# Two experts' results kept on chip, and up-products in halves, in a one-core mixture-of-experts block

## The chip, the core and the metric

The kernel runs on one core of a Trainium2 chip. The metric is the device time of one execution in microseconds (us). TensorE (PE) multiplies, VectorE (DVE) and ScalarE (ACT) move and combine tiles, GpSimd (POOL) issues the indirect transfers, and SyncE (SP) issues nearly all plain transfers. All transfers of the core share 16 DMA engines. TensorE's clock is either 2.4 GHz (shown as a granted clock of 1.00) or 1.2 GHz (0.50).

## What is computed

One residual block over 512 frames of 1024 values with 16 meta tokens ahead: two mixers (attention and pooling) are added to the stream, and then a mixture of experts. Only the last part matters here:

```python
def hierarchical_moe(x2, w_group, b_group, w_router, b_router, w1, w3, w2):
    # top-1 group of 4, then the top-2 of its 8 experts; combine holds the gates
    ...
    for g in range(N_EXPERT_GROUPS):
        h1 = jnp.einsum('td,edf->tef', x2, w1[g])
        h3 = jnp.einsum('td,edf->tef', x2, w3[g])
        hh = jax.nn.silu(h1) * h3 * combine[:, g, :, None]
        y = y + jnp.einsum('tef,efd->td', hh, w2[g])
    return y
...
        h = h + y_ffn.reshape(B, L, D_MODEL)
    return h[:, N_META:]
```

There are 32 experts. Each has 3 MB of float32 weights: w1 and w3 (1024x256, "up") and w2 (256x1024, "down"). Each token uses two experts, so 1024 token-expert pairs are spread over 32 experts.

## The kernel before

Each engine has its own instruction stream, written out by hand, and the streams meet at semaphores. Up to about 400 us the block computes the mixers, the routing table `idx` (which token row each expert slot takes, and where its result goes) and the gates. Experts are then handled one after the other, 64 slots each (`CAP`). A second pass over all experts exists for the case that an expert has more than 64 tokens; it lies in `If(fullest > CAP)` on every engine, behind a register load of `cmaxi`.

- **Weights.** SP's `load_expert` (lines 475 to 483) sends two 1 MB transfers for the up weights (`w13`, the profile calls it `w`) and one of 1 MB for the down weights (`w2s`). There are six slots (`RING`). A slot's `w` may be overwritten when `up2_done` says that the up-products of the expert six before are done, its `w2s` after `dn_done`. SP works in order: a wait holds up every later issue.
- **Rows in.** POOL gathers an expert's 64 tokens into `xg` (line 579), three buffers deep; PE turns them (line 1564), ACT copies the result to `xT` (line 878).
- **Up and down.** PE's loop `round_` does, for expert e: all 16 up-products of e+1 (`up_products`, line 1581), the transpose of `hh` of e (line 1595), the turn of the rows of e+2, and the down-products of e (line 1605). Each float32 product appears twice in the profile, so 16 show as x32. ACT's sigmoid (line 882) and three DVE operations (lines 1249 to 1253) make `hh` from the up-products; DVE copies its transpose to `hhT` (line 1255).
- **Rows out.** ACT copies the result to `ye` (line 895, 128x512 because the two halves of 64 rows of 1024 lie one under the other), and POOL scatters it to the DRAM buffer `y_rows` (line 592): two rows of 1024 values for each token, one for each of its experts.
- **The end.** POOL waits until all scatters have landed, loads `cmaxi` (line 628) and writes `landed_flag` (line 641). On it SP loads `y_rows` back into `yfin`, 8 transfers of 512 KB (line 524), DVE adds both results of a token block to `h2` (lines 1283 and 1285, 128x1024 each, 4 blocks), and SP writes each block out (line 528).

Of the kernel before, what the change touches and what calls it, by code (L numbers as in the profile page):

```python
# [20 lines left out]
F32 = mybir.dt.float32  # L21
# [7 lines left out]
P = 128  # L29
# [29 lines left out]
MOVES = [len(range(b, EXPERTS, ROWS)) for b in range(ROWS)]  # L59
BRANCH_K = (4, 5, 6, 7, 0, 1, 2, 3)  # L60
# [8 lines left out]
C_END = C_FOLD + NG + EXPERTS  # L69
# [4 lines left out]
def constants():  # L74
# [16 lines left out]
    c[:, C_FOLD:C_END] = i[:, None] % (P // 2) == np.arange(NG + EXPERTS)[None, :]  # L91
# [26 lines left out]
def program(nc, x, meta_tokens, norm_mix_g, w_in, b_forget, q_norm_g, k_norm_g, w_up_attn, w_pool,  # L118
# [29 lines left out]
    fold = cst[:, C_FOLD:C_END]  # L148
# [161 lines left out]
    yfin = sb("yfin", [P, NT, 2, D], 87.75)  # L310

# [7 lines left out]
    wf_zero, ld_wf = sem("wf_zero"), sem("ld_wf")  # L319
# [9 lines left out]
    ld_up = [sem(f"ld_up{s}") for s in range(RING)]  # L329
# [41 lines left out]
    flat_ok, lgT_zero, lg_ev, folded = (sem(n) for n in ("flat_ok", "lgT_zero", "lg_ev", "folded"))  # L371
    ge_in, ge_out, pe_in, pe_out = (sem(n) for n in ("ge_in", "ge_out", "pe_in", "pe_out"))
    ch_ok, before_done, cnt_done, cnt_ok = (sem(n) for n in ("ch_ok", "before_done", "cnt_done", "cnt_ok"))
    tab_in, weights_in, tab_done, tab_ok = (sem(n) for n in ("tab_in", "weights_in", "tab_done", "tab_ok"))
    xg_zero = sem("xg_zero")
# [6 lines left out]
    yf_ok = sem("yf_ok")  # L382
    passed = sem("passed")
# [16 lines left out]
    with nc.Block() as block:  # L400
# [3 lines left out]
        def _(sp):  # L404
# [7 lines left out]
            sp.wait_ge(wf_zero, 1)  # L412
# [35 lines left out]
            sp.dma_start(nfb_flat, nf_pairs[0:1, :].to_broadcast([P, 2 * L])).then_inc(ld_nfb, 16)  # L448
            with sp.Fori(1, PAIRS) as p:
# [8 lines left out]
            for q in range(4):  # L458
# [6 lines left out]
                if q == 0:  # L465
                    sp.dma_start(land_e[0][:, :, :], wout[:, :, 0:512]).then_inc(ld_e[0], 16)
# [8 lines left out]
            def load_expert(e, s, used=None):  # L475
# [3 lines left out]
                sp.dma_start(w13[s][:, 0, :, :], w1e[bass.ds(e, 1)].rearrange("o p h f -> p (o h) f")).then_inc(ld_up[s], 16)  # L479
                sp.dma_start(w13[s][:, 1, :, :], w3e[bass.ds(e, 1)].rearrange("o p h f -> p (o h) f")).then_inc(ld_up[s], 16)  # L480
# [30 lines left out]
            with sp.If(fullest > CAP):  # L511
                with sp.Fori(1, BLOCKS) as blk:
# [7 lines left out]
            sp.wait_ge(all_landed, 1)  # L520
# [5 lines left out]
            for i in range(NT):  # L526
                sp.wait_ge(yf_ok, i + 1)
                sp.dma_start(out_rows[i], h2[:, i, :]).then_inc(st_out, 16)
            sp.wait_ge(st_out, 16 * NT)
# [3 lines left out]
        def _(pool):  # L533
            pool.memset(wf[:, :, :], 0.0).then_inc(wf_zero, 1)
# [80 lines left out]


            pool.wait_ge(tab_ok, 1)
            pool.wait_ge(xg_zero, 1)
            for s in range(ROWS):
                gather(s, s, s + 1)  # L620
            round_(0, 0, first=True)
# [1030 lines left out]
```

## Time and profile before

| | us |
|---|---|
| median of 3 runs | 685.78 (684.74 to 685.99) |
| profiled execution, its own time | 682.47 |
| span of the profiled execution | 680.6 |
| PE busy in the span | 588.3 (86%) |
| mean DMA rate over the span | 223 GB/s |
| DMA rate from 430 to 637 us | 407 to 408 GB/s |

The profile is of one execution. Its span runs from the first to the last recorded work; 1.9 us of the execution lie outside it. The profiled execution is 3.3 us faster than the median of the runs shown.

The profile page gives busy time for each engine, the span in 40 slices, the transfer queues, the chain of work that ended last and the costliest groups of instructions. Further views used below are the timeline (instructions in order of time), the windows (busy time, clock and DMA share in stretches) and the view of one tile with the time from a transfer's issue to its landing. "idle before <- X" on a row names what the engine waited for last.

### The profile page before, as it was taken

To read this page: it belongs to the slowest core of one execution; us is meant where nothing else is said; L and a number is where in the kernel's file an instruction comes from. 1 tells how busy PE (TensorE), PEld (TensorE's weight loads), DVE (VectorE), ACT (ScalarE), POOL (GpSimd) and SP (SyncE) were. 2 spreads that over 40 slices of the span, in tenths; PEclk is the share of its full clock that TensorE was granted. 3 is DMA by queue.
4 is the path that set the end of the run, shared out by engine and by line. 5 is a ranking of instruction groups with operands and counts; after the bars stand their busy time and mean duration, and the time that the engine had idled before them with its cause. 6 is when DMAs were issued, how large, how long until landed. Compare 5 with 4: busy or idle time off the path is not lost. (4 is left out here: it accounts for less than half of the span.)

```text
span 680.6 us, 9233 instructions
## 1 busy us (share of the span) xinstructions
PE 588.3 (86%) x3400; PEld 405.9 (60%) x3400; DVE 261.2 (38%) x564; ACT 211.0 (31%) x387; POOL 93.0 (14%) x149
## 2 busy tenths in 40 slices
PE   2699999999999999999999966999999878787840
PEld 1685888866767676678888644555554444444420
DVE  3723433366666666577732660111111111111105
ACT  5431432413444444455414521222212111212110
POOL 3100000000000000000000021343333232322220
PEclk9699999999999999989999977999999898989885
DMA  7781300012312155111398677999999999999819
GB/s 259 194 266 48 137 0 0 1 56 35 82 56 85 59 93 185 62 62 62 127 388 319 239 298 271 352 406 406 407 407 408 408 407 407 408 406 408 324 48 353
DMA packets 59499, 152.08 MB, mean 223 GB/s; under 512 B 9752, under 2 KB 22552, under 8 KB 59472
## 3 DMA queue, kind: packets, MB, share of 16 engines
q1 hardware_dynamic: 53776, 141.23, 56.7%
q0 software_dynamic: 5120, 8.41, 3.4%
q10 hardware_dynamic: 576, 2.10, 0.8%
q8 instruction: 15, 0.25, 0.1%
q14 instruction: 12, 0.10, 0.0%
HBM read 147.49 MB, written 12.60 MB: 235 GB/s over the span
## 5 line engine op out<-in xcount | busy, mean ns | idle before, releaser
L1581 PE MATMUL ps<-w,xT 128*64 128x256 f32 x1024 | 125.1, 400 | 27.7 <-DMA w<-in_w 26.2
L1581 PEld LDWEIGHTS ps<-w,xT 128*64 128x64 f32 x1024 | 80.8, 144 | 81.8 <-issue 37.3
L1255 DVE COPY hhT<-ps 128x128 f32<-128x128 f32 x32 | 9.3, 292 | 196.9 <-PE ps L1595 196.9
L1605 PE MATMUL ps<-w2s,hhT 128*64 128x512 f32 x256 | 62.0, 605 | 0.8 <-DVE hhT L1255 0.8
L882 ACT ACTIVATE ex<-ps 128x128 f32<-128x128 f32 x32 | 8.9, 278 | 130.3 <-PE ps L1581 130.3
L579 POOL DMA_INDIRECT xg<-hn_rows,ixg x32 | 33.7, 1052 | 25.4 <-POOL ixg L576 25.4
L592 POOL DMA_INDIRECT y_rows<-ye,ixs x32 | 32.8, 1025 | 26.7 <-POOL ixs L589 25.5
L547 POOL COPY vN<-raw 128x512 f32 (+1 forms) x4 | 2.5, 617 | 229.8 <-PE ps L1468 117.9
L895 ACT ACTIVATE ye<-ps 128x512 f32<-128x512 f32 x32 | 19.1, 597 | 43.5 <-PE ps L1605 43.5
L1564 PE MATMUL ps<-cst,xg 128*128 128x128 f32 x128 | 22.3, 298 | 10.9 <-DMA xg<-hn_rows,ixg 10.9
L878 ACT ACTIVATE xT<-ps 128x512 f32<-128x512 f32 x32 | 19.1, 598 | 36.4 <-PE ps L1564 36.4
L1605 PEld LDWEIGHTS ps<-w2s,hhT 128*64 128x64 f32 x256 | 15.6, 136 | 23.1 <-issue 18.7
L752 ACT ACTIVATE probs<-sc,nmx 128x144 f32<-128x144 f32 (+3 forms) x32 | 18.1, 568 | 36.0 <-DVE nmx L1043 36.0
L1295 PE MATMUL ps<-hnT_hi,sta0hi 128*128 128x512 f32 x64 | 28.2, 441 | 0.0
L1295 PE MATMUL ps<-hnT_hi,sta1hi 128*128 128x512 f32 x64 | 26.3, 411 | 0.0
L1564 PEld LDWEIGHTS ps<-cst,xg 128*128 128x128 f32 x128 | 18.1, 208 | 13.1 <-DMA xg<-hn_rows,ixg 12.7
L1295 PE MATMUL ps<-mov0hi,hnT_hi 128*128 128x512 f32 x64 | 25.4, 397 | 0.0
L1295 PE MATMUL ps<-mov0hi,hnT_lo 128*128 128x512 f32 x64 | 25.3, 395 | 0.0
L1295 PE MATMUL ps<-hnT_hi,sta1lo 128*128 128x512 f32 x64 | 25.3, 395 | 0.0
L1295 PE MATMUL ps<-hnT_lo,sta1hi 128*128 128x512 f32 x64 | 25.3, 395 | 0.0
L1295 PE MATMUL ps<-mov0lo,hnT_hi 128*128 128x512 f32 x64 | 25.3, 395 | 0.0
L1295 PE MATMUL ps<-hnT_hi,sta0lo 128*128 128x512 f32 x64 | 25.3, 395 | 0.0
(273 smaller groups left out, 1142.8 us busy)
## 6 DMA issues: line engine op xcount, KB each, us to landing
w<-in_w SPq DMA_DIRECT2D x64, 1024.0 KB, 18.3
w2s<-in_w SPq DMA_DIRECT2D x32, 1024.0 KB, 20.2
land_b<-in_w_in SPq DMA_DIRECT2D x4, 2048.0 KB, 18.6
land_s<-in_w_in SPq DMA_DIRECT2D x8, 1024.0 KB, 10.2
land_e<-in_w_out SPq DMA_DIRECT2D x2, 2048.0 KB, 9.0
yfin<-y_rows SPq DMA_DIRECT2D x8, 512.0 KB, 7.2
nfb<-nf_rows SPq DMA_DIRECT2D x4, 528.0 KB, 4.2
xin<-in_x SPq DMA_DIRECT2D x4, 512.0 KB, 6.5
```

The costliest lines, as they stand in the source:

```text
L547: pool.tensor_copy(vN[:, :, :], raw[:, CV, :, cols])
L579: pool.indirect_dma_start(out=xg[b][:, :], out_offset=None, in_=hn2_rows, in_offset=bass.IndirectOffsetOnAxis(ap=ixg[b][:, 0:1], axis=0), ...
L592: pool.indirect_dma_start(out=y_rows, out_offset=bass.IndirectOffsetOnAxis(ap=ixs[b][:, 0:1], axis=0), in_=ye[b][:, :], in_offset=None, bo ...
L752: last = act.activation(probs[:, i % 2, a, 0:w], sc[:, a, 0:w], ACT.Exp, bias=nmx[:, a:a + 1], accum_out=rs[:, i % 2, a:a + 1])
L878: act.activation(xT[b][:, :], ps[b][:, :], ACT.Copy).then_inc(t_ev, 1)
L882: act.activation(ex[b][:, :], ps[2 + b][:, 0:P], ACT.Sigmoid).then_inc(e2_done, 1)
L895: act.activation(ye[s % ROWS][:, :], ps[6 + b][:, :], ACT.Copy).then_inc(y_ev, 1)
L1255: dve.tensor_copy(hhT[b][:, :], ps[4 + b][:, 0:P]).then_inc(ht_ev, 1)
L1295: last = mm(dst, held[u], moved[v], start=first and n == 0, stop=final and n == 2)
L1564: last = tp(ps[b][:, P * c:P * (c + 1)], xr[:, c, :], ident)
L1581: last = mm(ps[2 + b][CAP * fh:CAP * (fh + 1), 0:2 * P].rearrange("p (w f) -> p w f", w=2), held, w13[s][:, :, h, k:k + P], start=c == 0 a ...
L1605: last = mm(ps[6 + b][CAP * dh:CAP * (dh + 1), :], hhT[b][:, CAP * j:CAP * (j + 1)], w2s[s][:, j, 512 * dh:512 * (dh + 1)], start=j == 0, ...
```

## The change

- **Loads.** `load_expert` sends the up weights in four transfers of 512 KB: first the half h=0 of w1 and w3, then h=1. Each half of a slot has its own semaphore. The bytes are the same.
- **Up-products in halves.** `up_half(..., h)` does the 8 products of one half. In `round_`, half 0 of expert e+1 comes ahead of the transpose of e, and half 1 after the down-products of e. ACT's sigmoid of e+1 moves behind the copy `ye` of e.
- **Last two experts.** The results of experts 30 and 31 are not scattered. ACT copies them to `yl..hi` (fp32r), DVE writes the remainder to `yl..lo`, and PE adds them to eight PSUM banks that hold all 512 tokens, through one-hot matrices `put` that DVE builds before expert 0. Afterwards PE adds the second row of each token (`yfin[:, i, 1]`) by a product with the identity, and DVE adds the first row and the PSUM banks to `h2`.
- **The end.** SP loads `yfin` as soon as the scatters of experts 0 to 29 have landed; POOL's flag is used only in the branch for more than 64 tokens. The last token block is written out in two transfers.
- **Zeros.** Since 30 and 31 leave their rows of `y_rows` unwritten, SP first writes zeros to all of `y_rows` (8 transfers of 512 KB) behind the first load of `nfb`, from a tile that POOL clears.

```diff
             def load_expert(e, s, used=None):
...
-                sp.dma_start(w13[s][:, 0, :, :], w1e[bass.ds(e, 1)].rearrange("o p h f -> p (o h) f")).then_inc(ld_up[s], 16)
-                sp.dma_start(w13[s][:, 1, :, :], w3e[bass.ds(e, 1)].rearrange("o p h f -> p (o h) f")).then_inc(ld_up[s], 16)
+                for h in range(2):
+                    for w, we in enumerate((w1e, w3e)):
+                        sp.dma_start(w13[s][:, w, h:h + 1, :], we[bass.ds(e, 1), :, h, :].rearrange("o p f -> p o f")).then_inc(ld_up[s][h], 16)
...
-            sp.wait_ge(all_landed, 1)
+                sp.wait_ge(all_landed, 1)
+            for b in range(ROWS):
+                sp.wait_ge(sca[b], 16 * MOVED)
...
+            sp.wait_ge(zeroed, 2)
+            for a in range(2 * SEQ // P):
+                sp.dma_start(y_rows[2 * P * a:2 * P * (a + 1), :].rearrange("(p h) d -> p (h d)", h=2),
+                             zero_rows[:, :]).then_inc(st_zero, 16)
...
+            link(dve.tensor_copy(left_row[:, :], idx[:, 0, ROUNDS * RING:EXPERTS]))
+            for s in range(LEFT):
+                for i in range(NT):
+                    ins = ts(put[s][:, P * i:P * (i + 1)], cst[:, C_TOK:C_END], float(2 * P * i), left_row[:, s:s + 1],
+                             ALU.add, ALU.is_equal)
...
-                    if left > 1:
-                        sigmoid(e0 + (s + 1), 1 - b)
                     if left > 2:
                         x_ev(e0 + (s + 2), b)
...
                     act.activation(ye[s % ROWS][:, :], ps[6 + b][:, :], ACT.Copy).then_inc(y_ev, 1)
+                    if left > 1:
+                        sigmoid(e0 + (s + 1), 1 - b)
...
+            with dve.If(fullest < CAP + 1):
+                step = Chain(dve, chain_y)
+                first_result(0, step)
+                for i in range(NT):
+                    if i < NT - 1:
+                        first_result(i + 1, step)
+                    dve.wait_ge(sum_done, i + 1)
+                    for dh in range(2):
+                        half = h2[:, i, 512 * dh:512 * (dh + 1)]
+                        tt(half, half, ps[SUM_BANKS[i][dh]][:, :], ALU.add).then_inc(yf_ok, 1)
...
                     if left > 1:
-                        up_products((s + 1) % RING, 1 - b, e0 + (s + 1), loaded((s + 1) % RING, r if s < RING - 1 else r + 1, blk))
+                        up_half(*up_next, 0)
...
                     last.then_inc(dn_done, 1)
+                    if left > 1:
+                        up_half(*up_next, 1)
...
+            with pe.If(fullest < CAP + 1):
+                for i in range(NT):
+                    pe.wait_ge(ld_y[i][1], 16)
+                    for dh in range(2):
+                        last = mm(ps[SUM_BANKS[i][dh]][:, :], ident, yfin[:, i, 1, 512 * dh:512 * (dh + 1)],
+                                  start=False, stop=True)
+                    last.then_inc(sum_done, 1)
```

PE in the first round, from the turned rows of expert 1 to the down-products of expert 1. `w_N` is the slot of expert N, `w2s_200` and `w2s_201` the down weights of experts 0 and 1. Before:

```order
L1581 MATMUL ps<-w_1_195,xT_175 64x256 x16
L1595 MATMUL ps<-cst,hh_179 128x128
L1564 MATMUL ps<-cst,xg_173 128x128 x4
L1605 MATMUL ps<-w2s_200,hhT_181 64x512 x4
L1581 MATMUL ps<-w_2_196,xT_174 64x256 x16
```

Now:

```order
L1647 MATMUL ps<-w_1_195,xT_175 64x256 x8
L1667 MATMUL ps<-cst,hh_179 128x128
L1630 MATMUL ps<-cst,xg_173 128x128 x4
L1677 MATMUL ps<-w2s_200,hhT_181 64x512 x4
L1647 MATMUL ps<-w_1_195,xT_175 64x256 x8
L1647 MATMUL ps<-w_2_196,xT_174 64x256 x8
```

The down-products of expert 0 (`w2s_200`) stand 8 products earlier, and half of the up-products of expert 1 stands behind them.

PE at the end, from the last two experts on. `w_1`, `w2s_200` and `w2s_201` are now the up weights of expert 31 and the down weights of 30 and 31. Before:

```order
L1581 MATMUL ps<-w_1_195,xT_175 64x256 x16
L1595 MATMUL ps<-cst,hh_179 128x128
L1605 MATMUL ps<-w2s_200,hhT_181 64x512 x4
L1595 MATMUL ps<-cst,hh_180 128x128
L1605 MATMUL ps<-w2s_201,hhT_182 64x512 x4
```

Now:

```order
L1690 TENSOR_LOAD cmaxi
...
L1695 MATMUL ps<-cst,hh_179 128x128
L1701 MATMUL ps<-w2s_200,hhT_181 64x512 x4
L1647 MATMUL ps<-w_1_195,xT_175 64x256 x16
L1708 MATMUL ps<-yl0hi,put_209 128x512 x5
L1708 MATMUL ps<-yl0lo,put_209 128x512 x5
L1695 MATMUL ps<-cst,hh_180 128x128
L1701 MATMUL ps<-w2s_201,hhT_182 64x512 x4
...
L1708 MATMUL ps<-yl1hi,put_210 128x512 x7
```

The down-products of 30 stand ahead of the up-products of 31, and 10 of the 32 additions stand between these and expert 31's transpose; the other 22 follow its down-products.

DVE at the end, the additions to `h2` (`h_134`), with what each waits for. Before:

```order
L1283 TENSOR_TENSOR h_134<-h_134,yfin 128x1024 [waits ld_y2_0]
L1285 TENSOR_TENSOR h_134<-h_134,yfin 128x1024 [waits ld_y2_1,chain_v]
L1283 TENSOR_TENSOR h_134<-h_134,yfin 128x1024 [waits ld_y3_0]
L1285 TENSOR_TENSOR h_134<-h_134,yfin 128x1024 [waits ld_y3_1,chain_v]
```

Now:

```order
L1314 TENSOR_TENSOR h_134<-h_134,yfin 128x1024 [waits ld_y2_0]
L1351 TENSOR_TENSOR h_134<-h_134,ps 128x512 [waits sum_done,chain_y]
L1351 TENSOR_TENSOR h_134<-h_134,ps 128x512
L1314 TENSOR_TENSOR h_134<-h_134,yfin 128x1024 [waits ld_y3_0]
L1351 TENSOR_TENSOR h_134<-h_134,ps 128x512 [waits sum_done,chain_y]
```

The second row of each token no longer comes to DVE from `yfin` but from PSUM, in two pieces of 512, after PE has signalled `sum_done`.

## Rows read from the trace of the kernel before

**Rows 1.** Page, part 2: DMA share in 40 slices of 17 us, in tenths.
```profile
DMA  7781300012312155111398677999999999999819
```

**Rows 2.** Windows: stretch; busy PE, PEld, DVE, ACT, POOL; clock, DMA share, GB/s.
```profile
520.00:637.00 117.00, 92.55 (x626) 52.65 (x622) 14.03 (x56) 20.08 (x43) 34.45 (x56) 0.96 1.03 407
640.00:650.00 10.00, 10.00 (x71) 6.01 (x69) 0.99 (x4) 1.47 (x3) 1.18 (x2) 0.87 0.37 150
```

**Rows 3.** Timeline of the last three experts: start, us, engine, line, what.
```profile
639.09 1.45 PE L1581 MATMUL ps<-w,xT 128*64 128x256 f32 x6 [2.17 <-DMA w<-in_w]
...
646.97 3.67 PE L1581 MATMUL ps<-w,xT 128*64 128x256 f32 x32
...
648.90 1.00 POOL L592 DMA_INDIRECT y_rows<-ye,ixs  x1 [0.82 <-POOL ixs L589]
...
651.71 0.29 DVE L1253 TENSOR_TENSOR hh<-hh,ps 128x128 f32<-128x128 f32 x1
...
653.15 0.33 PE L1595 MATMUL ps<-cst,hh 128*128 128x128 f32 x1
...
653.86 1.94 PE L1605 MATMUL ps<-w2s,hhT 128*64 128x512 f32 x8 [0.38 <-DVE hhT L1255]
```

**Rows 4.** Chain of waits, in order of time: start, us, what.
```profile
660.04 0.50 POOLq L628
...
660.89 0.46 issue
...
664.97 10.20 DMA yfin<-y_rows
...
675.26 1.23 DVE h L1285
```

**Rows 5.** Timeline of the end: the loads of yfin and the first addition.
```profile
661.48 4.22 SPq L524 DMA_DIRECT2D yfin<-y_rows  x8
664.80 1.23 DVE L1283 TENSOR_TENSOR h<-h,yfin 128x1024 f32<-128x1024 f32 x1 [10.99 <-DMA yfin<-y_rows]
```

**Rows 6.** Timeline of the first experts.
```profile
419.74 0.35 DVE L1252 SCALAR_TENSOR_TENSOR hh<-ps,gcol,ex 128x128 f32<-128x128 f32 x1 [11.76 <-ACT ex L882]
...
420.75 3.67 PE L1581 MATMUL ps<-w,xT 128*64 128x256 f32 x32 [0.69 <-ACT xT L878]
...
425.09 1.94 PE L1605 MATMUL ps<-w2s,hhT 128*64 128x512 f32 x8
...
427.07 0.37 SPq L483 DMA_DIRECT2D w2s<-in_w  x1
```

**Rows 7.** Windows of 1 us among the first experts.
```profile
426.00:427.00 1.00, 1.00 (x8) 0.43 (x6) 0.00 (x0) 0.00 (x0) 0.00 (x0) 1.00 0.35 139
427.00:428.00 1.00, 1.00 (x14) 0.64 (x11) 0.00 (x0) 0.60 (x1) 0.16 (x1) 1.00 0.05 20
```

**Rows 8.** Tile w2s from 630 us on: expert 31's down weights, issued at 630.25.
```profile
DMA to landing us min/median/max: 19.1/19.1/19.1
```

**Rows 9.** Timeline: fp32r products of 512 columns, and four full float32 ones.
```profile
351.94 0.39 PE L1295 MATMUL ps<-mov1lo,mgT_hi 128*128 128x512 f32 x1
...
352.17 0.39 PE L1295 MATMUL ps<-mov1hi,mgT_lo 128*128 128x512 f32 x1
...
393.01 3.68 PE L1497 MATMUL ps<-cst 128*128 128x512 f32 x8
```

**Rows 10.** Groups by line, 375 to 431 us: DVE adding from PSUM; mean in ns.
```profile
L1119 DVE TENSOR_TENSOR h<-h,ps 128x512 f32<-128x512 f32 x4 | 2.7, 687 | 5.9 <-PE ps L1295 5.8
```

**Rows 11.** Tile out: the four writes of the result, 512 KB each.
```profile
DMA to landing us min/median/max: 3.7/5.9/8.8
```

**Rows 12.** Windows of the end, where all transfers are of 512 KB.
```profile
672.00:674.00 2.00, 0.00 (x0) 0.00 (x0) 1.72 (x3) 0.00 (x0) 0.00 (x0) 0.50 0.97 375
674.00:676.00 2.00, 0.00 (x0) 0.00 (x0) 1.77 (x2) 0.00 (x0) 0.00 (x0) 0.50 1.03 422
```

**Rows 13.** Page, part 5: the gathers.
```profile
L579 POOL DMA_INDIRECT xg<-hn_rows,ixg x32 | 33.7, 1052 | 25.4 <-POOL ixg L576 25.4
```

More of the change, by code:

```diff
@@ L68 @@
 C_FOLD = C_HALF + 1
[L69 removed]
+C_TOK = C_FOLD + NG + EXPERTS
+C_END = C_TOK + P
 NB = len(WINDOWS)
@@ L310, in program @@
     yfin = sb("yfin", [P, NT, 2, D], 87.75)
+    zero_rows = sb("zero_rows", [P, D], 66)
+    left_row = held("left_row", [P, LEFT])
+    place_at = (17, 56)
+    put = [sb(f"put{s}", [P, SEQ], place_at[s], F32R) for s in range(LEFT)]
+    yl = [[sb(f"yl{s}{n}", [P, 512], 135.75 + 4 * s + 2 * h, F32R) for h, n in enumerate(("hi", "lo"))]
+          for s in range(LEFT)]
     ps = [nc.alloc_psum_tensor(f"ps{b}", [P, 512], F32) for b in range(8)]
@@ L328, in program @@
     ld_gf = sem("ld_gf")
-    ld_up = [sem(f"ld_up{s}") for s in range(RING)]
+    ld_up = [[sem(f"ld_up{s}{h}") for h in range(2)] for s in range(RING)]
     ld_dn = [sem(f"ld_dn{s}") for s in range(RING)]
@@ L623, in _ @@
                 round_(r, r * RING)
-            last_rounds(0, 0)
-            for b in range(ROWS):
-                pool.wait_ge(sca[b], 16 * MOVES[b])
+            last_round(0, 0)
             pool.wait_ge(cnt_ok, 1)
@@ new lines, in add_left @@
+            def add_left(s, n, i, dh, first=False, last=False):
+                rows = slice(CAP * dh, CAP * (dh + 1))
+                return mm(ps[SUM_BANKS[i][dh]][:, :], put[s][rows, P * i:P * (i + 1)], yl[s][n][rows, :],
+                          start=first, stop=last)
+            down_left(0)
+            up_products(1, 1, EXPERTS - 1, 16 * LOADS[1])
+            pe.wait_ge(put_ok, 1)
+            pe.wait_ge(left_lo, 1)
+            free = [(i, dh) for i in range(NT) for dh in range(2) if SUM_BANKS[i][dh] not in (3, 5, 7)]
@@ new lines, in _ @@
+            for n in range(2):
+                for i, dh in free:
+                    add_left(0, n, i, dh, first=n == 0)
+            down_left(1)
+            for i, dh in ((2, 1), (3, 0)):
+                for n in range(2):
+                    add_left(0, n, i, dh, first=n == 0)
+            pe.wait_ge(left_hi, LEFT)
+            for i, dh in free + [(2, 1), (3, 0)]:
+                add_left(1, 0, i, dh)
+            pe.wait_ge(left_lo, LEFT)
+            for s in range(LEFT):
+                for n in range(2):
+                    add_left(s, n, 3, 1, first=s == 0 and n == 0)
@@ L1618, in _ @@
+            for i in range(NT):
+                for dh in range(2):
+                    if (i, dh) != (3, 1):
+                        add_left(1, 1, i, dh)
             with pe.If(fullest > CAP):
+                for i in range(NT):
+                    for dh in range(2):
+                        ins = add_left(1, 1, i, dh, last=True)
+                ins.then_inc(left_used, 1)
                 with pe.Fori(1, BLOCKS) as blk:
```

144 lines of the change are left out of this document (96 added, 48 removed).

## The prediction, made before the changed kernel had run

> **What bounds the kernel now.** I read the views in this order: the page's slices, windows by stage, the timeline of the last experts, the chain of waits, and then the first experts. The slices show the transfer engines full from slice 26 (about 430 us) to slice 37 [rows 1]. In the windows the rate there is 407 GB/s at a share of 1.03, while PE is busy for 92.55 of 117 us [rows 2]: in this stage the weights set the pace, and a faster order on PE gives nothing. From 640 to 650 us it is the other way round: PE is busy for all 10 us and the transfers are at 0.37 [rows 2]. So the weight stream hands over to PE at expert 30, whose up-products are the last work that waits for weights (2.17 us until 639.09) [rows 3]. From there PE goes on to the down-products of expert 31, which end at 653.86 + 1.94 = 655.8 [rows 3]. Behind it lies a serial tail: copy, scatter, POOL's register load and flag (660.04 to 661.35), SP's loads from 661.48, the last of which lands at 664.97 + 10.20 = 675.2, DVE's last addition until 676.5, and the last write [rows 4, 5]. The span ends at 680.6, so 24.8 us pass after the last product.
>
> **Change at the first experts.** After routing the stream is not yet full. From 426 to 428 us the share is 0.35 and then 0.05 [rows 7]: 0.65 + 0.95 = 1.6 us are idle. They end when SP may reload the down weights of slot 0, at 427.07, right after the first down-products (425.09, and the next product starts 1.8 us later) [rows 6]. These products now stand half an up-product earlier, 3.67 / 2 = 1.8 us. The next up weights still wait for the whole of expert 1's up-products, whose end does not move; the 1 MB of down weights (2.6 us at 407 GB/s) covers the time until then. What is late next is only the stream itself. I count 1.7 us gained, between 0 (if PE is held elsewhere) and 2. All later landings move by as much, since the stream stays full. DVE's nine operations for `put` come before its first work on an expert, where it sits idle for 11.76 us [rows 6]. At some 0.3 us each (the 128x128 operation of [rows 3] takes 0.29) they are 2.7 us and cost nothing; without that idle time they would delay expert 0 by these 2.7 us.
>
> **Zeros.** 4 MB written behind the first `nfb` take about 10 us at 407 GB/s. They fall into slices 5 to 8, of which three read 0 [rows 1], and the next load that SP issues there comes much later, so I take 0; above zero only if a later load had to queue, at most these 10 us.
>
> **Steady stage.** Bytes are the same. ACT's sigmoid moves behind the copy of the result, but that copy is made while PE does the second half (1.8 us), and DVE's work is covered by the next first half. As the stage waits for weights, 0 with bounds of 0 on both sides, apart from the rival on small transfers below.
>
> **Last experts.** The four 512 KB transfers of expert 30 end when its second transfer did, now 639.09 - 1.7 = 637.4. Its first half has landed 1 MB earlier, at 634.8. Now step by step with the durations of [rows 3]: first half 1.83, transpose and turn 0.8, down-products of 29 1.9 (end 639.3), second half 1.83 (641.1). `hh` follows 1.4 us after the up-products (650.64 to 652.0 in the rows), 642.5; PE's new register load hides under this (POOL's takes 0.5, its whole line some 0.75 [rows 4]). Transpose to down-products is 0.7, down-products 1.9: 645.1. Up-products of 31 take 3.67: 648.8; its weights were there by 646.97 before, so by 645.3 now.
>
> Ten additions come next. An fp32r product of 512 columns starts 0.23 us after the one ahead of it [rows 9], so 2.3 us, until 651.1; `hh` of 31 is ready at 650.2 beside them, so they add 0.9 us to the path. Transpose and down-products 0.7 + 1.9: 653.7, two us ahead of 655.8. The down weights of 31 landed at 649.35 before [rows 8], no bound. PE's ten additions could take half that, or more if the 64-row form is slower; the trace has no product over 64 rows, and I take the full-width row and keep 0.11 and 0.3 us as ends: 32 times these is 3.5 to 9.6 us, 7.2 in my sum. The lower end is from the up-products: they come at 3.67 / 32 = 0.115 us each for 256 columns [rows 3], while the full float32 ones take 3.68 / 8 = 0.46 for 512, so 0.23 for 256 [rows 9]; those over half of the columns run two side by side. If halves of the rows did too, the first block would be summed before DVE's 658.9, DVE would be done 2.1 us earlier, and the sum would give 675.6. The Trainium skill (TensorEngine Tiling (Array Packing), Tiling Modes and Theoretical Speedup) says that products over at most 64 rows can run two at a time. By it the additions would cost half and the time would be that of the lower end, 675.6 in place of 677.7; the trace shows it for columns, and no run here yet for rows.
>
> **The new end.** After 653.7: ACT's copy and DVE's remainder of expert 31, 0.7 each, until 655.1. PE meanwhile does four additions of 30 and the seven first parts of 31 (until 656.2), then eleven more (658.7), then a branch over the overflow block. POOL's comparable jump shows 0.46 us [rows 4]: 659.2. The identity products are full float32, 3.68 / 4 = 0.92 us each [rows 9], two for each block of tokens: the first block is summed at 661.0, the last at 666.5.
>
> DVE, from 655.1, needs 1.3 us for its own register load and branch, then two additions of 1.23 us (till 658.9), and waits for 661.0. From there on it is DVE that is late: eight additions of 0.69 from PSUM [rows 10] and two of 1.23 are 8.0, with some gaps 8.3: 669.3. The last half block is 256 KB; the last write of 512 KB landed in 3.7 us [rows 11], less 0.6 for the missing half: 3.1, and 0.1 more for the end. Span 672.5.
>
> Is `yfin` there in time? The down-products of 29 end 7.7 us earlier than before, at 639.3; POOL's scatter follows 1.9 us later as before (646.97 to 648.90 [rows 3]), and even with some 6 us to land, SP starts at about 647.5 in place of 661.48. The last load landed 13.7 us after the first was issued [rows 4, 5], so 661.2 now, ahead of its use at about 663. If the scatter took 10 us longer, DVE would wait; short of 2 us it costs nothing. POOL's scatters of 30 and 31 and its flag leave the path altogether.
>
> **Sum.** 680.6 - 672.5 = 8.1 us: 1.7 from the first experts, 0.4 more from the new order before the last down-products, and 24.8 - 18.8 = 6.0 from the tail. The execution's own 682.47 becomes 674.4. The profiled execution is 3.3 us faster than the median shown; taking the 8.1 off the median gives 677.7.
>
> **Rivals.** (a) **Small transfers are slower: the result is slower than before.** 64 more transfers in a stage that is bound by them. Where only 512 KB transfers run, two windows show 375 and 422 GB/s [rows 12]. At 375, the 207 us from 430 to 637 grow by 407/375 - 1 = 8.5%, 17.7 us: 695.4. It decides from 8.1 / 207 = 3.9% on, that is below 392 GB/s. Against it: the share in the 375 window is 0.97, a window with a gap, and 422 is faster than 407. The Trainium skill (DMA: Bandwidth & Descriptors, Rules for kernel authors) asks for transfers of 1 MiB and more for full bandwidth, which speaks against this split; the 422 GB/s do not agree with a loss at this size. 6%.
> (b) **PE runs at 1.2 GHz in the end.** If the clock fell after expert 31's up-products and stayed low, everything of PE after 648.8 would double: additions 14.4, identity products 14.7, transpose and down-products 5, branch 0.5, so 683.4, then 1.4 of DVE and 3.2 to land: 688, which is 7.4 us slower, 693.2. Waits of PE there are short, and the same waits before show 0.87 for 640 to 650 including the low start [rows 2]. 2%. A smaller form is likely enough: PE waits for 30's first half and starts it cold, as it did at 639.09; that costs some 1.7 us: 679.4. 20%.
> (c) **The new end eats more of the gain.** Jumps of PE and DVE over long blocks stall for 1 us more each, the start is cold, and the first experts give nothing: 8.1 - 1 - 1.7 - 1.7 = 3.7 us, 682.1. For it: none of these jumps is on the path now. 12%.
> (d) **The change is not in effect** because an expert has over 64 tokens: then the old path runs. The page counts 32 gathers [rows 13], one for each expert, so only one pass. 0%.
>
> **How the numbers follow.** Forecast 677.7 with 60%, its own range 675 to 679.4 (side-by-side additions and a quicker end below, cold start above). With (b), small form, and (c) 92% lie faster; of (c) I give 3 points to no change. Slower: (a) and (b) without the mild forms, 7%. The range of 8 in 10 is 674.5 to 682.3: below it lie 5%, above it some 12%. A measurement of this kernel can tell about 0.2% (1.4 us) from no change. Faster 0.90, same 0.03, slower 0.07.
>
> **What would show it.** Right: the share at 426 to 428 us near 1; the last weights some 1.7 us earlier; PE's first half of expert 30 at about 635; `yfin` loads from about 647; DVE's additions from PSUM back to back from about 661. Wrong: a rate under 400 GB/s from 430 to 637; PE at 0.50 after 650; a long idle stretch of DVE behind its register load; or a load of `land_s` or `nfb` held up by the zeros.

## The result, and the profile after

| | before | after |
|---|---|---|
| median, us (4 runs each) | 685.88 (684.74 to 686.05) | 676.91 (676.21 to 677.66) |
| ratio | | 0.9875 (95% interval 0.986 to 0.9891) |
| profiled execution, its own time | 682.47 | 677.01 |
| span | 680.6 | 675.1 |

The change makes the kernel 1.25% faster. The medians fall by 9.0 us, but the two profiled executions only by 5.5. So the trace before stood 3.4 us under its median, and the one after stands at its own. How each step came out is read from the traces, not from the median.

The page of the changed kernel, the same slices as in [rows 1]:

```profile
DMA  7792640012412155112399576999999999999963
```

The fifth and the sixth slice read 6 and 4 where they read 3 and 0: these are the zeros. The two behind them are still at 0, so the queue runs empty again before the next load. Its windows of the stage that waits for weights, and of the first experts, which answer to [rows 2, 7]:

```profile
426.00:427.00 1.00, 1.00 (x14) 0.65 (x10) 0.64 (x2) 0.13 (x1) 1.00 (x2) 1.00 0.92 381
427.00:428.00 1.00, 1.00 (x11) 0.61 (x7) 0.17 (x1) 0.00 (x0) 0.20 (x2) 1.00 1.06 426
430.00:520.00 90.00, 86.70 (x632) 48.20 (x630) 14.04 (x56) 20.59 (x42) 34.36 (x56) 1.00 1.03 407
520.00:630.00 110.00, 88.90 (x593) 47.95 (x591) 13.04 (x52) 19.33 (x40) 31.91 (x52) 0.94 1.03 407
...
657.00:659.00 2.00, 0.00 (x0) 0.00 (x0) 0.64 (x1) 0.00 (x0) 0.00 (x0) 0.89 1.04 410
659.00:665.00 6.00, 4.37 (x5) 1.85 (x6) 0.49 (x1) 0.00 (x0) 0.00 (x0) 0.50 0.10 36
```

The hole at 426 to 428 us is gone (0.92 and 1.06 for 0.35 and 0.05). The rate of the stage is 407 GB/s as it was, though two of three megabytes now come in transfers of 512 KB. The last two rows show the new end: from 657 to 659 us PE does nothing, and from 659 to 665 it runs at a granted clock of 0.50 (1.2 GHz).

PE's timeline of the last experts, after; it answers to [rows 3]:

```profile
419.52 1.95 PE L1647 MATMUL ps<-w,xT 128*64 128x256 f32 x16 [0.69 <-ACT xT L910]
...
633.63 2.71 PE L1647 MATMUL ps<-w,xT 128*64 128x256 f32 x16 [2.16 <-DMA w<-in_w]
...
643.32 1.94 PE L1701 MATMUL ps<-w2s,hhT 128*64 128x512 f32 x8 [0.38 <-DVE hhT L1299]
...
648.64 0.96 PE L1708 MATMUL ps<-yl0hi,put 64*128 64x512 f32 x5
649.21 1.08 PE L1708 MATMUL ps<-yl0lo,put 64*128 64x512 f32 x5
...
650.93 1.94 PE L1701 MATMUL ps<-w2s,hhT 128*64 128x512 f32 x8 [0.38 <-DVE hhT L1299]
```

The ten additions of expert 30's result take 1.65 us from first start to last end (648.64 to 650.29). That is 0.165 us each, where I had taken 0.23. They run in pairs: of two later ones, one on each half of the rows, the row is as long (0.40 us) as that of a single one (0.39):

```profile
653.13 0.40 PE L1708 MATMUL ps<-yl0lo,put 64*128 64x512 f32 x2
654.59 0.39 PE L1708 MATMUL ps<-yl1lo,put 64*128 64x512 f32 x1
```

The last down-products end at 650.93 + 1.94 = 652.87.

The chain of waits at its end, after (before: [rows 4]):

```profile
650.93 1.94 PE ps L1701 x8
653.56 2.61 PE ps L1708 x16
656.17 4.46 issue
660.63 3.79 PE ps L1755 x4
```

"issue" is time in which PE waits for nothing that the profile shows. It lies between the last addition (line 1708) and the first product with the identity (line 1755). What stands there in the code is the branch over the block for an expert with over 64 tokens. DVE's timeline of the same end (before: [rows 5]):

```profile
655.15 2.48 DVE L1314 TENSOR_TENSOR h<-h,yfin 128x1024 f32<-128x1024 f32 x2 [0.92 <-issue]
664.51 1.28 DVE L1351 TENSOR_TENSOR h<-h,ps 128x512 f32<-128x512 f32 x2 [6.87 <-PE ps L1755]
...
669.42 2.48 DVE L1351 TENSOR_TENSOR h<-h,ps 128x512 f32<-128x512 f32 x4
```

DVE waits 6.87 us for PE's first identity products. From the last down-products to the end of the span it takes 675.1 - 652.87 = 22.2 us, where I forecast 18.8.

### The profile page after: what moved, and what is told of

Read it like the earlier page. It is cut to its first block, busy times and chain, and to the rows that moved or that the text cites. A ratio compares the mean times of both kernels' runs of the same rounds, so it can differ in the third digit from the quotient of the medians.

```text
span 675.1 us, 9481 instructions
## 1 busy us (share of the span) xinstructions
PE 602.6 (89%) x3448; PEld 409.3 (61%) x3448; DVE 264.5 (39%) x579; ACT 211.1 (31%) x387; POOL 91.3 (14%) x145
## 4 chain that ended last, share of the span: by engine, by line
PE 62%; DMA 20%; DVE 5%; issue 5%; SPq 3%; ACT 3%; POOL 1%; POOLq 0%; DVEq 0%; ACTq 0%
PE ps L1361 38%; DMA w<-in_w 10%; DMA xg<-hn_rows,ixg 9%; PE ps L1677 4%; PE ps L1647 3%; PE ps L1534 3%; SPq L499 2%; PE ps L1462 2%; PE ps L1478 2%; PE ps L1630 2%; DMA xin<-in_x 1%; PE ps L1417 1%; ACT probs L784 1%; PE ps L1708 1%; ACT ye L925 1%
## 5 line engine op out<-in xcount | busy, mean ns | idle before, releaser
L1647 PE MATMUL ps<-w,xT 128*64 128x256 f32 x1024 | 127.0, 399 | 24.4 <-DMA w<-in_w 22.9
L1647 PEld LDWEIGHTS ps<-w,xT 128*64 128x64 f32 x1024 | 77.0, 143 | 80.7 <-issue 38.5
L1296 DVE SCALAR_TENSOR_TENSOR hh<-ps,gcol,ex 128x128 f32<-128x128 f32 x32 | 11.2, 350 | 141.0 <-ACT ex L914 141.0
L1677 PE MATMUL ps<-w2s,hhT 128*64 128x512 f32 x240 | 58.6, 609 | 0.0
L623 POOL DMA_INDIRECT y_rows<-ye,ixs x30 | 30.8, 1026 | 25.2 <-POOL ixs L620 24.1
L1361 PE MATMUL ps<-hnT_lo,sta0hi 128*128 128x512 f32 x64 | 25.2, 394 | 0.0
## 6 DMA issues: line engine op xcount, KB each, us to landing
land_b<-in_w_in SPq DMA_DIRECT2D x4, 2048.0 KB, 18.9
```

The lines of the kernel that those rows point to most:

```text
L623: pool.indirect_dma_start(out=y_rows, out_offset=bass.IndirectOffsetOnAxis(ap=ixs[b][:, 0:1], axis=0), in_=ye[b][:, :], in_offset=None, bo ...
L1361: last = mm(dst, held[u], moved[v], start=first and n == 0, stop=final and n == 2)
L1647: last = mm(ps[2 + b][CAP * fh:CAP * (fh + 1), 0:2 * P].rearrange("p (w f) -> p w f", w=2), held, w13[s][:, :, h, k:k + P], start=c == 0 a ...
L1677: last = mm(ps[6 + b][CAP * dh:CAP * (dh + 1), :], hhT[b][:, CAP * j:CAP * (j + 1)], w2s[s][:, j, 512 * dh:512 * (dh + 1)], start=j == 0, ...
```

## Experiments

Since the front of the program varies (last section), spans are compared from the start of expert 1's up-products, called S below: 419.52 for the changed kernel, 420.75 before [rows 6]. Over all fourteen traces S lies between 419.09 and 423.11.

**1. PE's usual case ahead of the block it jumps over.** The theory: jumping over a long block costs PE the 4.46 us.

```diff
+            with pe.If(fullest < CAP + 1):
+                ... (the identity products)
             with pe.If(fullest > CAP):
                 ... (additions once more, second pass)
-            with pe.If(fullest < CAP + 1):
-                ...
```

> PE's block for the usual case (the identity products) stands ahead of its overflow block, so that PE need not jump over the latter before them; the overflow block follows. Nothing else differs from the changed kernel. Theory 1 (the 4.46 us in which PE idles from 656.17 to 660.63 are its jump over the long overflow block, and the clock of 0.50 behind it comes from that idling): the gap shrinks to under 1 us, the first identity products run at full clock (1.8 us for a block of tokens instead of 3.8), DVE's first addition from PSUM moves from 664.5 to about 658.4, right behind its two additions from yfin, and the time falls by some 6 us to about 670.8. Rival (the gap is a wait for yfin or for the transfers, which are busy until about 660): the gap stays where it is, 676.9 within 1 us.

Measured: 674.15 us (670.24 to 675.78), ratio 0.9848 (0.9811 to 0.9885). PE's timeline of this variant:

```profile
657.67 1.11 PE L1708 MATMUL ps<-yl1lo,put 64*128 64x512 f32 x6
658.70 7.13 PE L1738 MATMUL ps<-yfin,cst 128*128 128x512 f32 x16
```

and DVE's:

```profile
657.77 2.49 DVE L1314 TENSOR_TENSOR h<-h,yfin 128x1024 f32<-128x1024 f32 x2 [0.93 <-issue]
660.79 1.28 DVE L1351 TENSOR_TENSOR h<-h,ps 128x512 f32<-128x512 f32 x2 [0.54 <-PE ps L1738]
```

The stretch is gone, the sixteen products take 7.13 us for 9.47, and DVE waits 0.54 us for 6.87. From the last addition's end to the span's end it is 672.4 - 658.78 = 13.6 us, against 675.1 - 656.17 = 18.9. From S (422.06) to the end it is 250.4 us, where the changed kernel takes 255.6. The time itself fell less than I expected (674.15, and not 670.8): S came 2.5 us later in this trace, and the interval of the ratio still meets that of the changed kernel.

**2. The same jump, made short.** PE's part of the second pass is left out of the block. It is not run for these inputs (with others the result would be wrong), and PE jumps all the same.

```diff
             with pe.If(fullest > CAP):
                 for i in range(NT): ...
-                with pe.Fori(1, BLOCKS) as blk:
-                    ...
             with pe.If(fullest < CAP + 1):
```

> The changed kernel with PE's part of the second pass left out of its block for an expert with too many tokens (that part is not run for these inputs; with others the result would be wrong). The block keeps its few waits, so PE still jumps over it, but only a few instructions far. Theory 1 (the length jumped over, so fetching instructions from far away, makes the stretch): the idle 4.46 us ahead of the identity products fall below 1.5 us, and the clock stays at 1.00 or 0.90; span 4 to 5 us less behind the end of the last additions. Rival A (any branch not foreseen costs the same, long or short): the stretch stays at 4 us or more. Rival B (a wait for the loaded results that the trace does not name): it stays at 4 us too, but then the variant with the block ahead could not have started at once, as it did.

Measured, one execution: 673.75 us. PE's timeline of it:

```profile
658.13 1.11 PE L1708 MATMUL ps<-yl1lo,put 64*128 64x512 f32 x6
659.17 7.36 PE L1743 MATMUL ps<-yfin,cst 128*128 128x512 f32 x16
```

No stretch, with the branch still there: the end takes 671.9 - 659.24 = 12.7 us, 6.2 less than the changed kernel's 18.9 and more than the 4 to 5 expected, since the products behind it run at full clock too (7.36 us for 9.47). The 0.9 us by which experiment 1's end is longer lie behind DVE's last addition (4.2 us to the end of the span, and 3.2 here). So it is the length of what is jumped over that makes the stretch, not the branch and not a wait for the data.

The Trainium skill (Runtime: NRT & Kernel Launch, Instruction fetch mechanics) says that a taken branch whose target is not in the instruction window has to fetch it before work goes on. The three traces agree: 4.46 us over the long block, none over the short one or with the usual case ahead.

The traces also hold transfers of the kind "instruction". In the changed kernel one of 16 KB runs from 657.84 to 658.91 us, inside the stretch (656.17 to 660.63), beside two of 8 KB. The stretch stands in six traces (this one and experiments 3, 6, 9, 10 and 11; 4.42 to 4.70 us). In each, such a transfer of 16 KB begins 1.6 to 1.8 us after the stretch does and ends 1.6 to 1.8 us ahead of PE's next product. In experiments 1 and 2 it comes as well (from 660.54 and from 661.10), but while PE works. The trace does not name the engine that it serves, and what fills the rest of the stretch stays open.

**3. The changed kernel again, on another chip.**

> The changed kernel as it is, on the chip of its variants. Both theories: 0.9875 of the kernel before, as measured first, so about 675 to 677 us where before takes 684 to 686; PE's line with the identity products again begins with an idle stretch of over 4 us that nothing in the trace ends, and the granted clock falls to 0.50 behind it. If the stretch is missing or much shorter in this second trace, it was an accident of one execution and not the jump.

Measured: 678.53 us (678.16 to 679.7) beside 683.39 (681.79 to 685.97), ratio 0.993 (0.9912 to 0.9948). PE's row:

```profile
662.76 8.82 PE L1755 MATMUL ps<-yfin,cst 128*128 128x512 f32 x16 [4.53 <-issue]
```

The stretch is there again, and the sixteen products behind it take 8.82 us (9.47 in the first trace). The gain, though, is 4.9 us here and not 9.0, and the two intervals do not meet; I expected 0.9875. The traces, from S on, are nearer to this second ratio (below).

**4. Both engines' usual case ahead.** As 1, and DVE's two blocks change places too.

> The usual-case block of PE and that of DVE both stand ahead of their blocks for an expert with too many tokens. With PE's block ahead, DVE works without a pause from the end of the last additions on. Theory 1 (a long jump costs an engine time to fetch its instructions, so DVE's jump costs what its idle row shows, 0.9 us in all with the register load): DVE's pause ahead of its first addition of a result falls from 0.93 to 0.5 us, so 0.3 to 0.5 us less than the variant with PE's block alone, some 5.5 us of the end less than the changed kernel: 0.983 to 0.986 of the kernel before. Rival: a jump of DVE costs nothing and the 0.93 us are the register load: no difference from the variant with PE's block alone.

Measured: 673.8 us (671.23 to 676.01), ratio 0.9859 (0.9835 to 0.9883). DVE's timeline:

```profile
655.10 2.49 DVE L1314 TENSOR_TENSOR h<-h,yfin 128x1024 f32<-128x1024 f32 x2 [0.33 <-issue]
658.71 1.29 DVE L1325 TENSOR_TENSOR h<-h,ps 128x512 f32<-128x512 f32 x2 [1.12 <-PE ps L1738]
```

DVE's pause falls from 0.93 to 0.33, so its jump does cost 0.6 us. But DVE then waits 1.12 us for PE where it waited 0.54: 0.58 of the 0.60 are lost again. The saving of 0.3 to 0.5 us is not there. The changed kernel took 678.53 us on this chip (experiment 3), so both blocks ahead are worth 4.7 us, and the intervals of the two ratios do not meet.

**5. POOL takes two of DVE's additions.**

```diff
+            with pool.If(fullest < CAP + 1):
+                for i in (2, 3):
+                    pool.wait_ge(ld_y[i][0], 16)
+                    pool.tensor_tensor(h2[:, i, :], h2[:, i, :], yfin[:, i, 0, :], ALU.add).then_inc(ld_y[i][0], 1)
```

> As the variant with both blocks ahead, and POOL adds the first results of token blocks 2 and 3 to h, which takes two additions of 1.25 us off DVE. From the trace of the variant with PE's block ahead: DVE worked from 657.8 to 668.2 us without a pause, 8 additions of 0.62 and 4 of 1.24; PE's last identity product ended at 665.8. Theory (DVE bounds the end once PE's jump is gone): PE's products bound it instead, the last addition ends some 1.2 us after them, so 1.0 to 1.3 us less. Rival: POOL shares the way to the memory with DVE or its own additions are late (it waits for the loads of 3.6 to 10.5 us landing, and takes 2.3 us each): the end is the same or up to 2 us later.

Measured: 671.79 us (670.88 to 673.22), ratio 0.9827 (0.9807 to 0.9846). DVE's last rows are now a wait for PE each:

```profile
664.32 1.29 DVE L1330 TENSOR_TENSOR h<-h,ps 128x512 f32<-128x512 f32 x2 [0.50 <-PE ps L1743]
666.31 1.28 DVE L1330 TENSOR_TENSOR h<-h,ps 128x512 f32<-128x512 f32 x2 [0.70 <-PE ps L1743]
```

From the end of PE's last addition (658.86) to DVE's last end (667.59) it is 8.7 us; with DVE doing all of it, in experiment 1, 668.18 - 658.78 = 9.4, and 9.4 in experiment 4 too. So 0.7 us, a little under the 1.0 to 1.3 expected, and PE is the bound as the theory said. The medians of 4 and 5, from the same chip, differ by 2.0 us (673.8 and 671.79), with intervals that still meet.

**6. Halves undone; the kept results stay.** The up weights come in two transfers of 1 MB, PE does whole up-products, and ACT's sigmoid stands ahead of the copy.

> The changed kernel with the halves undone: two loads of 1 MB for the up weights, all up-products of the next expert in one piece ahead of the transpose, the sigmoid ahead of the copy of the result, as before. The kept results and the new end stay. Theory (the halves give 1.7 us at the first experts and about 1.4 us at expert 30, where the first half need not wait for the second): 3 us slower than the changed kernel, 680. Rival A (the halves give only the 1.7 us at the first experts): 678.6. Rival B (small loads cost what they bring, or more): 676.9 or less, with a rate over the stage from 430 to 630 us above 407 GB/s.

Measured: 679.73 us (678.3 to 682.87), ratio 0.9939 (0.9916 to 0.9963). The interval meets that of experiment 3, so the medians alone do not show what the halves are worth. From S to the end the trace has 258.5 us, where the changed kernel has 255.6 (256.2 in experiment 3): 2.3 to 2.9 us for the halves, and 3 were expected.

**7. The halves alone**, on the kernel before.

> The kernel before with the halves alone: four loads of 512 KB, the up-products in two pieces around the neighbour's down-products, the sigmoid behind the copy. Results of all experts are scattered, and the old end stays. Theory (the halves move the end of the last down-products by 1.7 us plus some 1.2 us, and the old end follows it unchanged): 2.9 us faster than before, 683.0; the transfers have no hole at 426 to 428 us. Rival A (only the hole counts): 684.2. Rival B (small loads are slower): not below 685.9.

Measured: 681.43 us (678.76 to 684.78), ratio 0.997 (0.9945 to 0.9994). That is 2.1 us, between theory (2.9) and rival A (1.7), and the transfers have no hole (1.00 and 0.94 at 426 to 428 us). So the kept results alone bring 0.6%, the halves alone 0.3%.

**8. The kernel before, profiled again.**

> The kernel before once more, unchanged, for a second trace of it: the first was of an execution 3.3 us under the median. If that execution was quick by chance in one place, this trace shows a span nearer to 684 and the place where it is longer; one candidate is TensorE's clock behind short waits, another the landing of weights between 430 and 640 us. If the second trace is as short as the first, the profiled execution is quicker than unprofiled ones for another reason.

Measured: 681.98 us, span 680.2. Its PE row at S:

```profile
419.35 3.67 PE L1581 MATMUL ps<-w,xT 128*64 128x256 f32 x32 [0.69 <-ACT xT L878]
```

So S to the end is 680.2 - 419.35 = 260.9 us here and 680.6 - 420.75 = 259.9 in the first trace; for the changed kernel it is 675.1 - 419.52 = 255.6, and 676.8 - 420.64 = 256.2 in experiment 3. The change is worth 3.7 to 5.3 us behind S. This execution is 1.6 us under its chip's median (683.55). Those of experiments 1, 6 and 7 lie within 0.4 us of theirs, so a profiled execution is not quicker as such.

**9 and 10. Order of PE and size of transfers apart.** In 9, PE and ACT keep the new order and the loads are whole again; in 10 the loads stay split and the order is the old one.

```diff
-                for h in range(2):
-                    for w, we in enumerate((w1e, w3e)):
-                        sp.dma_start(w13[s][:, w, h:h + 1, :], ...).then_inc(ld_up[s][h], 16)
+                for w, we in enumerate((w1e, w3e)):
+                    sp.dma_start(w13[s][:, w, :, :], ...).then_inc(ld_up[s][0], 16)
```
```diff
                     if left > 1:
-                        up_half(*up_next, 0)
+                        up_products(*up_next)
                     ...
-                    if left > 1:
-                        up_half(*up_next, 1)
```

> The changed kernel with PE's and ACT's new order kept, but the up weights fetched as two transfers of 1 MB again, so that a first half waits for both. Counted from the start of expert 0's up-products to the end of the span (the changed kernel: 262.3 and 263.0 us; with halves undone altogether: 265.1). Theory 1 (two gains: PE's order lifts the hole at the first experts, split transfers let expert 30 start earlier): the share of the DMA engines at 426 to 428 us stays near 0.9, but expert 30's first half starts some 2.5 us later behind expert 0's start than the 220.8 of the changed kernel; 264.5 to 265.5 us in this count, 0.992 to 0.996 of the kernel before. Rival (the order on PE is all that counts, and what one large transfer lacks in earliness it gains in rate): 262.5 to 263.5.

> The changed kernel with the up weights fetched in transfers of 512 KB, halves first, but PE and ACT in the old order: both halves of the up-products, then the neighbour's down-products. Theory 1: the hole at 426 to 428 us is back (share under 0.8, 1 to 1.7 us lost), but expert 30's products start when its first half is there; its end then waits only for the second half. Because down-products of 29 now follow up-products of 30 instead of filling the 2.5 us between the halves, but 30's own no longer wait 1.16 us for hh, some 1 us is lost at the end: in the same count 264 to 265.5 us. Rival (the split transfers bring all of it): 262.3 to 263.3.

Measured: 677.93 us (675.18 to 681.49), 0.9923 (0.9894 to 0.9952), and 677.87 (676.58 to 679.46), 0.9911 (0.988 to 0.9943): the times don't tell them apart. In the windows they differ as expected: the transfers have no hole in 9 (1.03 and 1.01 from 426 to 428 us), and in 10 it is back (0.58 and 0.04 from 427 to 429). PE's rows of 9:

```profile
419.48 1.95 PE L1646 MATMUL ps<-w,xT 128*64 128x256 f32 x16 [0.69 <-ACT xT L909]
...
636.17 1.95 PE L1646 MATMUL ps<-w,xT 128*64 128x256 f32 x16 [0.58 <-DMA w<-in_w]
...
651.95 1.94 PE L1700 MATMUL ps<-w2s,hhT 128*64 128x512 f32 x8 [0.39 <-DVE hhT L1298]
```

and of 10:

```profile
421.68 2.60 PE L1647 MATMUL ps<-w,xT 128*64 128x256 f32 x22 [0.69 <-ACT xT L910]
...
637.32 1.95 PE L1647 MATMUL ps<-w,xT 128*64 128x256 f32 x16 [1.44 <-DMA w<-in_w]
639.96 1.95 PE L1647 MATMUL ps<-w,xT 128*64 128x256 f32 x16 [0.69 <-DMA w<-in_w]
...
645.16 1.94 PE L1699 MATMUL ps<-w2s,hhT 128*64 128x512 f32 x8 [0.38 <-DVE hhT L1299]
...
652.77 1.94 PE L1699 MATMUL ps<-w2s,hhT 128*64 128x512 f32 x8 [0.39 <-DVE hhT L1299]
```

| from S, us | changed | 3: changed again | 9: whole loads | 10: old order | 6: both undone |
|---|---|---|---|---|---|
| expert 30's products start | 214.1 | 215.0 | 216.7 | 215.6 | 218.1 |
| expert 31's down-products start | 231.4 | 232.4 | 232.5 | 231.1 | 234.3 |
| between the two | 17.3 | 17.4 | 15.8 | 15.5 | 16.2 |
| end of the span | 255.6 | 256.2 | 256.8 | 255.9 | 258.5 |

In the first line the two parts add up: 2.6 us for the split transfers, 1.5 for the hole, together 4.1 where 4.0 were measured. But the same kernel differs by 0.9 us there from one trace to the other, so each part is good to about 1 us. In the second line 9, 10 and the changed kernel cannot be told apart.

The third line shows why. In the changed kernel PE waits 2.16 us for expert 30's weights and starts cold, that is in part at half clock (2.71 us for the first half, 3.42 in experiment 3); in 9 and 10 it waits less and starts warm (1.95). That is not the work of the order or of the loads. Experiment 4 has both as in the changed kernel, and its trace starts warm, with 15.8 us between the two, while experiment 1's starts cold, with 17.3; in experiment 5 the long wait and the cold start fall on the expert ahead, at 629.43. Rows of experiments 3, 4 and 5:

```profile
635.61 3.42 PE L1647 MATMUL ps<-w,xT 128*64 128x256 f32 x16 [2.15 <-DMA w<-in_w]
...
635.70 1.95 PE L1647 MATMUL ps<-w,xT 128*64 128x256 f32 x16 [0.61 <-DMA w<-in_w]
...
629.43 3.52 PE L1652 MATMUL ps<-w,xT 128*64 128x256 f32 x16 [2.29 <-DMA w<-in_w]
```

Of traces that start warm, the old order takes 15.5 us and the new one 15.8. So at expert 30 the cold start costs 1.5 us, and the new order 0.3. Of my counts from expert 0 (264.5 to 265.5 and 264 to 265.5) both came out low: 676.3 - 412.77 = 263.5, which is in the rival's range, and 677.6 - 413.85 = 263.8, between rival and theory.

**11. Zeros written twice.**

> The changed kernel with 4 MB more of zeros written behind its own, into DRAM that nothing reads: the eight writes of 512 KB are doubled. Theory (SP's queue has room there, from some 79 to over 100 us): the last of the writes is done before the next load is asked for at over 130 us, no wait of another engine grows, and the start of expert 0's up-products is where it was, 412.5 to 415.2 us. Rival (the writes hold up what comes behind them on SP's queue, or share the engines with it): that start moves by the time of 4 MB more, 8 to 14 us, and half of that was the price of the change's own zeros, which I set at nothing.

Measured, one execution: 677.71 us. SP's queue:

```profile
78.39 8.05 SPq L465 DMA_DIRECT2D y_rows<-zero_rows  x8
86.49 10.19 SPq L468 DMA_DIRECT2D y_spare<-zero_rows  x8
```

Expert 0's up-products start at 413.58, within the 412.5 to 415.6 of the others, and 8 to 14 us of delay are not there. The zeros cost nothing that shows.

**12. Old order at every sixth expert, 30 among them**, on top of 5: there both halves stand ahead of the neighbour's down-products, the loads stay split.

> The variant in which POOL adds two results, with one edit more: at every sixth expert, expert 30 among them, PE does both halves of the up-products ahead of the neighbour's down-products (weights still in split transfers). Theory: the halves' order is worth something only where down-products free a slot early, at the first experts; at expert 30 it costs PE a wait of 1.16 us for hh, and the cold start falls on more products. So the share at 426 to 428 us stays at 0.9, the wait of 1.16 us for hh goes, and expert 31's down-products start 1 to 2 us earlier behind the start of expert 1's up-products than the 231.4 us of the changed kernel and the 230.5 of the variant without this edit: 229 to 230; 0.980 to 0.983 of the kernel before. Rival (down-products of 29 behind both halves only move the same work, and what the wait gives is taken by idling for the second half): 230.5 to 231.5 in this count and no difference in the time.

Measured: 672.31 us (669.6 to 672.69), ratio 0.9822 (0.9793 to 0.9851), the same as 5. From S to expert 31's down-products it is 652.00 - 422.26 = 229.7 us, in the range of the theory, and the wait for `hh` is gone. But experiment 4, without this edit, has 651.46 - 421.78 = 229.7 as well. Counted from the start of expert 30's products, the edit brings 0.3 us (15.5 for 15.8 in experiments 4 and 5). And PE's last products now wait for `yfin`:

```profile
657.17 3.70 PE L1747 MATMUL ps<-yfin,cst 128*128 128x512 f32 x8
661.43 1.98 PE L1747 MATMUL ps<-yfin,cst 128*128 128x512 f32 x4 [0.56 <-DMA yfin<-y_rows]
663.93 1.98 PE L1747 MATMUL ps<-yfin,cst 128*128 128x512 f32 x4 [0.52 <-DMA yfin<-y_rows]
```

The loads of `yfin` are issued 7.2 us ahead of the last addition's end (650.06 to 657.2), against 8.5 in experiment 5 (650.38 to 658.86). Counted from S, down-products of 29 come 2.2 us later in this order and the loads, which wait for the scatters, 0.5 later; the additions end 0.8 earlier. The gain on PE is given back to that wait.

## Why the prediction came out as it did

**First experts (1.7 us): right.** The down weights are reloaded at 424.12 in place of 427.07; counted from S that is 4.6 us in place of 6.3, so 1.7 earlier. Undoing the order alone (10) delays expert 30's products by 1.5 us (0.6 against experiment 3).

**Zeros and steady stage (0): right.** Experiment 11, and 407 GB/s in both windows. Rival (a), small transfers slower, fell with them. The rule of the Trainium skill (DMA: Bandwidth & Descriptors, Rules for kernel authors) on transfers of 1 MiB, which I had set beside it, is not borne out by the loads of 512 KB in this stage: 407 GB/s both ways.

**Last experts (down-products of 31 done at 653.7): 652.87.** In the profile's own time this is 0.8 early, but S came 1.2 us early too; from S it is 0.4 late. Two terms were off and nearly cancel. The additions were cheaper: 1.65 us for ten instead of 2.3. From the start of the first five to that of the next five it is 0.57 us (648.64 to 649.21), 0.114 us each, which is the lower bound that I took from the up-products; the sixteen in the chain take 2.61 us, 0.163 each. The Trainium skill (TensorEngine Tiling (Array Packing), Tiling Modes and Theoretical Speedup) says that products over at most 64 rows can run two at a time. The trace agrees: two of them, one on each half of the rows, take 0.40 us together. The start of expert 30 was dearer: cold, 2.71 us for 1.83, and the products behind it up to 0.3 slower each. That is the small form of rival (b), to which I gave 20%; by the traces that start warm (experiments 9 and 10) it costs 1.5 us, and only some executions have it at expert 30.

**New end (18.8 us): 22.2. Here the prediction failed.** The step is "then a branch over the overflow block. POOL's comparable jump shows 0.46 us". It took 4.46, and 4.53 on another chip. Behind it PE was at half clock, so the first four rows of identity products took 3.79 us instead of 1.84. Both together are 6.0 us more; the additions ahead were 1.7 us quicker than priced (5.0 forecast from the end of the down-products to the last addition, 3.3 measured), so DVE's first addition from PSUM came 11.6 us after the down-products (664.51 - 652.87) and not 7.3. DVE's own part was 7.4 us, not 8.3, and its register load and branch 0.92, not 1.3. 4.3 less 0.9 is the 3.4 us by which the end is longer. Rival (c) had this mechanism, priced at 1 us, and two of my signs of being wrong appeared: PE at 0.50 after 650 us, and DVE idle for 6.87 us. The jump on POOL was no measure for this one: none of the rows that I had showed PE jumping over a block of this length.

**Sum: 8.1 us forecast in the trace's own terms, 5.5 measured, of which 1.2 are a luckier front.** Behind S it is 4.3 (259.9 to 255.6), or 3.7 to 5.3 with the second traces. The 3.8 us that are missing are the 0.4 before the last down-products and the 3.4 of the end. That the median forecast, 677.7, lies within 0.8 us of 676.91 is therefore partly chance: the error of the end (3.4 us) is about what the trace before stood under its median (3.4), a difference I had assumed to stay and that the changed kernel did not show. What the change is worth on average stays open between 0.9875 and 0.993; experiment 3 says that chip and run matter by as much as the end's mis-sized term.

**Do the parts add?** Kept results alone 0.6%, halves alone 0.3%, together 0.7 to 1.25%: yes, within these intervals. But within the halves, order and split loads (9, 10) each give nearly what both do. From S to the end 9 takes 256.8 us and 10 255.9, the changed kernel 255.6 and 256.2. The changed kernel's traces have the cold start of expert 30 (1.5 us), and those of 9 and 10 have not; that may hide what the second part brings. No trace of the changed kernel with a warm start is there to show it.

## What to carry to other kernels

A long conditional block that is never entered can still cost time when an engine jumps over it on the critical path (here 4.5 us, and none over a short block; no length between was tried); put the usual case ahead of the rare one, on the engine that works last, and take the price of a jump from one over a block of like size. When work is moved forward, ask which load follows the moved step: here the end was bounded by PE's jump, then by DVE, then by PE, and at last by the loads of `yfin`, and each fix showed the next. Before you explain a difference of 1 us between two variants, look at a second trace of one of them. A profiled execution that is well under its median gives the size of single steps, not the distance of the new median.

## What the runs showed of the hardware

- A jump over PE's second pass: 4.42 to 4.70 us in six traces with nothing to wait for, against none over a short block. A transfer of 16 KB of the kind "instruction" lies in each. DVE's jump over its block costs 0.6 us (0.93 to 0.33). POOL's row behind its register load, before the change, is 0.46.
- After 4.46 us without work PE's granted clock was 0.50 from 659 to 665 us; without the pause (experiment 1, 658 to 668 us) it was 1.00.
- A wait of some 2.1 us for weights was followed by a cold start (2.71 and 3.42 us for sixteen products, 1.95 warm). It fell on expert 30 in some traces and on expert 29 in another, with the same code up to there.
- fp32r products over 64 rows and 512 columns, alternating between the two halves of the rows, come at 0.114 us each, in pairs, against 0.23 over 128 rows; sixteen in mixed order take 0.163 us each.
- The front varies between executions of one kernel. After the same 1.59 us wait of PE near 290 us the clock is sometimes at half for a while: the window from 288 to 296 us shows 0.79 in the first trace of before and 1.00 in that of after, but 1.00 in experiment 8 (before) and 0.79 in experiment 3 (after). The change has no part in it. The window in the changed kernel's first trace:

```profile
288.00:296.00 8.00, 6.41 (x34) 5.13 (x31) 6.81 (x11) 7.38 (x12) 0.53 (x1) 1.00 0.00 0
```

and in its trace on the other chip (the clock is the number before the last two):

```profile
288.00:296.00 8.00, 6.41 (x25) 4.99 (x24) 6.64 (x10) 7.34 (x12) 0.52 (x1) 0.79 0.00 0
```

Expert 1 began at 419.52 and at 420.64, so 1.1 us of the front lie between the two.
